# One launch, three edits: a scan's output product begun inside the scan, mix output products that hold two pairs, and a gate's exponential moved into an entry

## The chip, the cores and the metric

The kernel runs on one core of a Trainium2 chip. The metric is the device time of one execution in microseconds. TensorE (PE in the rows, with its weight loads as PEld) multiplies; VectorE (DVE) and ScalarE (ACT) do elementwise work; SyncE (SP) issues the loads from memory. Each engine takes its own instructions in program order and waits on semaphores that other engines raise.

## The reference

One call runs a four-layer network over 256 tokens of width 1024. The first block has two layers. Each multiplies the normalised input by a wide matrix, runs three branches (a gated linear recurrence, a second one, and sparse attention), mixes them with sigmoid gates, multiplies by an output matrix, and follows with a gated feed-forward part. The second block has one layer of pooling and chunked attention and one state-space layer, each followed by 32 experts. Cut to what the change touches:

```python
def hybrid_mixer(...):                       # first block, layers 0 and 1
    ... = split_cols(h @ w_in)
    log_f = logaddexp(log(lbh), log1p(-lbh) + log_sigmoid(hf))      # the forget gate
    o_hg = chunked_gated_linear_attention(silu(hq), -expm1(log_f), hi, log_f)
    ...
    m = g0 * (y_hg @ w_br_hg) + g1 * (y_gla @ w_br_gla) + g2 * (y_nsa @ w_br_nsa)
    return m @ w_out                          # the mix output product

def pooling_layer(...):                       # second block, first layer
    mix = concatenate([a_out, b_out]) @ mix_w_out

def mamba2_mixer(...):                        # second block, second layer
    y = y_diag + y_off + xs * D_skip          # the scan, 32 heads in 8 groups
    g = y * silu(z)                           # 16 tiles of 128 features
    g = g * rsqrt(mean(g * g over a group) + EPS) * norm_w
    return g @ w_out                          # 2048 x 1024: the scan's output product
```

## The kernel before

Activations lie with features on the partitions: 128 features by 256 tokens is a tile, and a vector of width 1024 is 8 tiles. Weights come as a stream of units of 128x1024 (8 blocks of 128x128). A unit takes three steps: SP loads it into `raw`, ACT rounds it into `high` (L312), and DVE takes `low = raw - high` (L315). All three arrays have four slots, so a unit's rounding waits until PE has finished the unit four places earlier (`unit_done`). Every product of an activation, also split into a high and a low part, with a block is three matmuls of 256 columns (`three_products`, L378 to L380), which PE issues about 0.12 us apart. Output tiles come in pairs that share a PSUM bank. DVE's work for a pair stands between the low parts of its units: `units[:-1]`, then the pair, then `units[-1]`.

The program is a chain of stages whose order on each engine is the order in which the code writes it; nothing is planned at run time. Four places matter here.

**Entry** (`Entry`, `project`, and the end of `feed_forward`). The next wide product starts on the unnormalised input while its norm is still computed. The first four pairs of the first block's projections (`hf` twice, `hq` twice) are formed this way; ACT's order is set in `Entry.scalar`. In layer 0 ACT also issues four parameter loads there (L636 to L639).

**Forget gate** (`prepare_hgrn`, L1224). DVE copies `hf` to `dist`; ACT forms Abs, Exp and Ln on it (`log_sigmoid_tail`, L1220 to L1222); DVE forms `c` and `hk` and a second `dist`; ACT takes an Exp and a second Abs, Exp, Ln; DVE forms the gate `hf` (L1265), on which the scan of the first branch begins (L1393). The low parts of the units that PE needs next stand in DVE's queue behind the first half of this chain. PE's next wait on it is before `keep_busy` (L609) in `linear_attention`, released by L1410.

**Mix output product** (`Residual`, L787). The gates' mix is split into high and low two tiles at a time (`split_mix`, L2126), and `tensor_held` (L423) forms the first pair's tiles over blocks 0 to 5 of both tiles, then blocks 6 and 7 of both. The product waits for part k/2 of the split at each even k. After pair j, PE adds the squares of pair j-1 (`add_sums`, L912, or `add_squares`, L658), which need DVE's sum (L821, L823), and in an entry also DVE's weighing and ACT's rounding before ACT's squares (L647). The form serves three products: layers 0 and 1 of the first block, and the pooling layer of the second.

**Scan's end and its product** (`mamba`, L2905). For the last groups of 256 features DVE gates and normalises (L3242), ACT rounds `zh` (L3316) and DVE takes `zl` (L3248), while PE turns sums and spreads them (L3154, L3162) with `keep_busy` matmuls between. The product of 16 input tiles by 8 output tiles is a stage of its own behind it (`residual_product`).

Of the kernel before, what the change touches and what calls it, by code (L numbers as in the profile page):

```python
# [215 lines left out]

def moe_units(w1, w3, w2):
# [165 lines left out]
class Product:  # L383
# [39 lines left out]
    def tensor_held(self, pe, x, ready):  # L423

        b, before, done, tiles = self.pairs[0]
        assert self.kt == BLOCKS and tiles == 2 and self.block0 % BLOCKS == 0
        if before:
            pe.wait_ge(self.banks.read[b], before)
        xh, xl = x
        held = BLOCKS - 2  # L430
        for ks in (range(held), range(held, BLOCKS)):
            for m in range(2):
                i = self.block0 // BLOCKS + m
                if ks[0] == 0:
                    self.units.arrived(pe, i)
                high, low = self.units.halves(i)
                for k in ks:
                    if k % 2 == 0:
                        ready(pe, k // 2)
                    ins = three_products(pe, self.banks.ps[:, self.banks.first + b, m * T:(m + 1) * T],  # L440
                                         (high[:, k * P:(k + 1) * P], low[:, k * P:(k + 1) * P]),
                                         (xh[:, k, :], xl[:, k, :]), k == m == 0, k == BLOCKS - 1, skip_group_check=True)
                if ks[0] == held:
                    ins.then_inc(self.units.ring.unit_done.sem, 1)
# [60 lines left out]
def hybrid_and_moe(nc, stream, const_in, par1_in, lb_in, par2_in, par3_in, ada_in, c_in, bias_in, x_in, out):  # L505
    with ExitStack() as everywhere:
# [282 lines left out]
        class Residual:  # L789
# [3 lines left out]
            def __init__(self, n_units, kt, x, gate=None):  # L793
                self.w, self.n, self.x, self.gate = ring.claim(n_units), n_units, x, gate
                self.prod = Product(self.w, 0, KD, kt, banks)
                self.ready, self.idle = None, 0
# [11 lines left out]
            def unit(self, dve, i):  # L808
                self.w.vector(dve, i)

            def scalar(self, act, j):
                for i in self.prod.units_of(j):
                    self.w.scalar(act, i)
# [47 lines left out]
        class Entry:  # L861
# [103 lines left out]
            def scalar(self, act, res, product):  # L965
# [116 lines left out]
        class Projections:  # L1082
# [78 lines left out]
            def vector(self, dve, p):  # L1161
                name, prod, j = self.pairs[p]
                units = self.units(p)
# [27 lines left out]
        def project(proj, n, entry):  # L1191
# [4 lines left out]
            with new_stage() as block:  # L1196
# [10 lines left out]
                def _(act):  # L1207
                    entry.scalar(act, None, lambda act, j: proj.early_scalar(act, mine[j]))

                @block.vector  # L1210
                def _(dve):
                    entry.vector(dve, None, lambda dve, j: proj.early_vector(dve, mine[j], entry.row_twice()))

# [10 lines left out]
        def prepare_hgrn(layer, proj, n):  # L1224


            c, dist = W[:, 1, :], W[:, 2, :]
# [3 lines left out]
            with new_stage() as block:  # L1231
# [14 lines left out]
                def _(dve):  # L1246
# [5 lines left out]
                    tell(dve.tensor_copy(dist, flat(hf[:, :, :])), to_act)  # L1252
# [9 lines left out]
                    proj.vector(dve, mine[0])  # L1262
# [9 lines left out]
                def _(act):  # L1272
                    log_sigmoid_tail(act, dist, (to_act.sem, to_act.base + 1), to_dve)
                    proj.scalar(act, mine[0])
                    act.wait_ge(to_act.sem, to_act.base + 2)
                    act.activation(flat(hk[:, :, :]), flat(hk[:, :, :]), ACT.Exp)
                    log_sigmoid_tail(act, dist, (to_act.sem, to_act.base + 3), to_dve)
# [857 lines left out]
        def feed_forward(mix, turns, out, w, prod, mods, down, entry, entry2, proj):  # L2135
# [13 lines left out]
            with new_stage() as block:  # L2149
# [32 lines left out]
                def _(act):  # L2182
# [31 lines left out]
                    if proj is not None:  # L2214
                        entry2.scalar(act, down, lambda act, j: proj.early_scalar(act, projected[j]))
# [702 lines left out]
        def mamba(norm):  # L2918
# [193 lines left out]
            sums_at = ps[:, 5, 0:TT * SSM_G].rearrange("p (t g) -> p t g", t=TT)  # L3112
            with new_stage() as block:
# [311 lines left out]
```

## Time and profile before

| | us |
|---|---|
| median of three runs | 2077.39 (2074.11 to 2078.36) |
| the profiled execution | 2070.91 |
| its span in the trace | 2069.1 |
| PE busy | 1986.2 (96%) |
| DVE busy | 1446.2 (70%) |
| ACT busy | 1035.8 (50%) |

The span is the stretch that the trace covers; 1.8 us of the profiled execution lie around it. In the rows a time in front is the start from the span's beginning, the next the duration, and brackets hold the idle time before the instruction on its engine and what ended it. A row may stand for several instructions of one kind ("x2"). Matmuls overlap, so one of 0.28 us is followed by the next after 0.12 us. PEclk is the granted TensorE clock as a part of 2.4 GHz, so 0.50 is 1.2 GHz.

### The profile page before, as it was taken

The page shows a single profiled execution, that of the slowest core. Times are in us where ns is not written, and L with a number is a line of the kernel's source. Part 1 is how long each engine was busy: PE and PEld are TensorE (multiplying, and loading weights), DVE is VectorE, ACT ScalarE, POOL GpSimd, SP SyncE. Part 2 cuts the span into 40 slices and gives each one's busy share as a digit, 9 for nine tenths or more (in the row PEclk, how much of TensorE's full clock was granted, in tenths as well). Part 3 has the DMA queues.
Part 4 walks back from the last instruction along what each step waited for, and adds up shares of the span by engine and source line. Part 5 has one row for each costly group of instructions (what it writes and reads, how often), then busy time and mean ns, then how long its engine had stood idle before and what let it go on. Part 6 is the DMA issues. An engine that isn't in the chain of part 4 may idle for free.

```text
span 2069.1 us, 40471 instructions
## 1 busy us (share of the span) xinstructions
PE 1986.2 (96%) x17190; PEld 1942.8 (94%) x17190; DVE 1446.2 (70%) x2389; ACT 1035.8 (50%) x1480; POOL 8.7 (0%) x17
## 2 busy tenths in 40 slices
PE   7899999999989999999999899999899999999998
PEld 7899999999989899999999889999889999999998
DVE  5867777787578777768756757777759775665554
ACT  5754554544375555545444454444366664444443
POOL 0000000000000000000000000000000000000000
PEclk9999999999999999999999999999999999999999
DMA  6433533697544343348865236788725423365552
GB/s 208 132 114 103 194 113 132 216 321 260 182 143 133 124 158 118 124 173 285 305 203 191 92 109 227 292 310 295 287 90 174 154 94 111 122 202 187 192 193 93
DMA packets 101844, 370.18 MB, mean 179 GB/s; under 512 B 11552, under 2 KB 11936, under 8 KB 101536
## 3 DMA queue, kind: packets, MB, share of 16 engines
q1 hardware_dynamic: 100368, 363.38, 51.7%
q10 hardware_dynamic: 1296, 4.21, 0.6%
q8 instruction: 136, 2.23, 0.4%
q14 instruction: 44, 0.36, 0.1%
HBM read 366.50 MB, written 1.05 MB: 178 GB/s over the span
## 4 chain that ended last, share of the span: by engine, by line
PE 57%; DVE 22%; DMA 9%; ACT 7%; issue 5%; SPq 0%; ACTq 0%; DVEq 0%
PE ps L378 15%; PE ps L380 15%; PE ps L379 15%; DVE low L315 7%; DMA ada_rows<-in_ada 5%; DMA raw<-in_stream 4%; ACT high L312 3%; DVE ada_rows L2107 3%; PE ps L609 1%; DVE sq L3058 1%; PE ps L658 1%; PE ps L2039 1%; PE ps L1599 1%; PE ps L3143 1%; PE ps L912 1%
## 5 line engine op out<-in xcount | busy, mean ns | idle before, releaser
L315 DVE TENSOR_TENSOR low<-raw,high 128x1024 fp32r<-128x1024 f32 x590 | 717.6, 1221 | 368.5 <-ACT high L312 367.5
L378 PE MATMUL ps<-hh,high 128*128 128x256 f32 x2832 | 803.6, 284 | 23.2 <-DVE low L315 16.0
L312 ACT CAST high<-raw 128x1024 fp32r<-128x1024 f32 x590 | 612.7, 1047 | 423.9 <-PE ps L380 324.1
L379 PE MATMUL ps<-hh,low 128*128 128x256 f32 x2832 | 788.4, 278 | 0.0
L380 PE MATMUL ps<-hl,high 128*128 128x256 f32 x2832 | 788.2, 278 | 0.0
L378 PEld LDWEIGHTS ps<-hh,high 128*128 128x128 f32 x2832 | 535.5, 189 | 32.7 <-issue 17.6
L379 PEld LDWEIGHTS ps<-hh,low 128*128 128x128 f32 x2832 | 535.6, 189 | 1.2 <-issue 0.5
L380 PEld LDWEIGHTS ps<-hl,high 128*128 128x128 f32 x2832 | 535.7, 189 | 0.0
L378 PE MATMUL ps<-ffn_high,high 128*128 128x256 f32 x672 | 192.1, 286 | 4.2 <-DVE ffn_low L2126 4.2
L379 PE MATMUL ps<-ffn_high,low 128*128 128x256 f32 x672 | 189.3, 282 | 0.0
L380 PE MATMUL ps<-ffn_low,high 128*128 128x256 f32 x672 | 189.2, 281 | 0.0
L378 PE MATMUL ps<-hidden_high_half,high 128*128 128x256 f32 x512 | 142.6, 279 | 6.2 <-DVE hidden_low_half L2835 6.2
L379 PE MATMUL ps<-hidden_high_half,low 128*128 128x256 f32 x512 | 142.2, 278 | 0.0
L380 PE MATMUL ps<-hidden_low_half,high 128*128 128x256 f32 x512 | 142.1, 278 | 0.0
L2107 DVE SCALAR_TENSOR_TENSOR ada_rows<-ada_rows,c_act 128x1024 f32<-128x1024 f32 x96 | 115.7, 1219 | 35.4 <-DMA ada_rows<-in_ada 35.4
L378 PEld LDWEIGHTS ps<-ffn_high,high 128*128 128x128 f32 x672 | 127.7, 190 | 5.1 <-DVE ffn_low L2126 4.7
L379 PEld LDWEIGHTS ps<-ffn_high,low 128*128 128x128 f32 x672 | 128.9, 192 | 0.2
L380 PEld LDWEIGHTS ps<-ffn_low,high 128*128 128x128 f32 x672 | 128.5, 191 | 0.0
L378 PEld LDWEIGHTS ps<-hidden_high_half,high 128*128 128x128 f32 x512 | 96.9, 189 | 6.8 <-DVE hidden_low_half L2835 6.8
L379 PEld LDWEIGHTS ps<-hidden_high_half,low 128*128 128x128 f32 x512 | 96.9, 189 | 0.0
L380 PEld LDWEIGHTS ps<-hidden_low_half,high 128*128 128x128 f32 x512 | 96.8, 189 | 0.0
L609 PE MATMUL ps<-const 128*128 128x256 f32 x264 | 67.2, 403 | 6.6 <-DVE sq L1410 4.4
(468 smaller groups left out, 2816.6 us busy)
## 6 DMA issues: line engine op xcount, KB each, us to landing
raw<-in_stream SPq DMA_DIRECT2D x590, 512.0 KB, 4.2
ada_rows<-in_ada SPq DMA_DIRECT2D x96, 512.0 KB, 5.4
c_act<-in_c SPq DMA_DIRECT2D x3, 512.0 KB, 4.3
bias<-in_bias ACTq DMA_DIRECT2D x1, 1536.0 KB, 8.7
xT<-in_xT SPq DMA_DIRECT2D x4, 256.0 KB, 5.6
out<-xT SPq DMA_DIRECT2D x4, 256.0 KB, 2.1
par<-in_par ACTq DMA_DIRECT2D x1, 842.0 KB, 11.2
hybrid_const<-in_const ACTq DMA_DIRECT2D x1, 800.0 KB, 5.9
```

The source lines that it names most:

```text
L312: return act.copy(self.high[:, slot, :], self.raw[:, slot, :])
L315: return dve.tensor_tensor(self.low[:, slot, :], self.raw[:, slot, :], self.high[:, slot, :].bitcast(F32), ALU.subtract)
L378: pe.matmul(out, sh, mh, start=start, stop=False, **more)
L379: pe.matmul(out, sl, mh, start=False, stop=False, **more)
L380: return pe.matmul(out, sh, ml, start=False, stop=stop, **more)
L609: pe.matmul(ps[:, bank, 0:T], ones, const[:, 0:T], start=True, stop=True)
L658: ins = pe.matmul(ps[:, bank, t:t + 1], of(k)[:, t * P:(t + 1) * P], ones[:, 0:1], start=(k == t == 0), stop=(k == KD - 1), skip_group_che ...
L912: ins = pe.matmul(ps[:, 4 + t, 0:1], sq[:, k, t * P:(t + 1) * P], ones[:, 0:1], start=(k == 0), stop=(k == KD - 1), skip_group_check=True)
L1599: ins = pe.matmul(ps[:, 4 + i % 2, lo:hi], q_of(i, t), k_of(i, hi - lo), start=True, stop=True)
L2039: ins = pe.matmul(o, vsw[:, s, NSA_G * b + g, half], turned(2 * h + b)[:, (t + s) * P:(t + s + 1) * P], start=False, stop=(odd == b == 1 a ...
L2107: dve.scalar_tensor_tensor(r, r, 1.0, self.c[:, :], ALU.mult, ALU.mult, accum_out=mod[:, row // ADA, row % ADA:row % ADA + 1]) \
L3058: ins = dve.scalar_tensor_tensor(buf[:, m, s:T], acc[:, m * T:(m + 1) * T - s], conv_w[:, SSM_CONV - 1 - s, 2 * j + m:2 * j + m + 1], buf[ ...
```

## The change

**Forget gate's Exp in the entry.** ACT now forms Abs and Exp of `hf` in the entry, between the roundings of the second `hf` pair's units and of the third input part, into `sq`. `prepare_hgrn` starts with Ln, and DVE's copy is gone. DVE takes the first low part of the stage before the second `dist`.

**Mix output products.** Blocks 0 to 5 of both tiles of pairs 0 and 1 come first; then blocks 6, 7 of pair 0; then, as pair 1's turn, blocks 6, 7 of pair 1.

**Scan's output product.** The weight stream carries the first halves of output tiles 0 to 3 as the product's first four units, then their second halves (`halves_first`). Blocks 0 to 7 of those four tiles are formed in the scan: tile 0 ahead of head 30's outputs, tiles 1 to 3 in place of the `keep_busy` matmuls, tile 3 in two parts around the last spread. Rounding and low parts of the four units that follow move into the scan as well. The product's own stage starts with blocks 8 to 11 of those tiles, then 12 to 15 of pair 0, then of pair 1.

```diff
+    def tensor_part(self, pe, x, j, ks, tiles=range(2), ready=None):
...
+        for m in tiles:
+            i = self.block0 // BLOCKS + 2 * j + m
+            if ks[0] == 0:
+                self.units.arrived(pe, i)
+            high, low = self.units.halves(i)
+            for k in ks:
+                if ready is not None and k % 2 == 0:
+                    ready(pe, k // 2)
+                ins = three_products(pe, ...)
+            if ks[-1] == BLOCKS - 1:
+                ins.then_inc(self.units.ring.unit_done.sem, 1)
...
             def tensor(self, pe, j):
-                if j == 0 and self.ready is not None and self.prod.kt == KD:
-                    self.prod.tensor_held(pe, self.x, self.ready)
+                if j < self.halved:
+                    first = [(i, m, range(KD, KD + KD // 2)) for i in range(self.halved if j == 0 else 0) for m in range(2)]
+                    for i, m, ks in first + [(j, m, range(KD + KD // 2, KS)) for m in range(2)]:
+                        self.prod.tensor_half(pe, self.x, i, m, ks, self.ready)
+                elif j < 2 and self.ready is not None and self.prod.kt == KD:
+                    held = range(KD - 2)
+                    for i in range(2 if j == 0 else 0):
+                        self.prod.tensor_part(pe, self.x, i, held, ready=self.ready)
+                    self.prod.tensor_part(pe, self.x, j, range(held.stop, KD), ready=self.ready)
...
                 if res is None:
                     bounds_exponentials(act)
                     late_parameters(act)
+                if beside is not None:
+                    beside(act)
                 self.round(act, c + 2)
...
+        def forget_exponentials(act, proj):
+            done = InOrder(act, act_step)
+            proj.after_read(act, "hf")
+            done(act.activation(dist, flat(hf[:, :, :]), ACT.Abs))
+            done(act.activation(dist, dist, ACT.Exp, scale=-1.0))
...
-                    tell(dve.tensor_copy(dist, flat(hf[:, :, :])), to_act)
                     dve.wait_ge(to_dve.sem, to_dve.base + 1)
...
                     tell(dve.tensor_tensor(flat(hk[:, :, :]), c, flat(hf[:, :, :]), ALU.subtract), to_act)
+                    proj.w.vector(dve, proj.units(mine[0])[0])
                     for h in range(HG_H):
                         ins = dve.tensor_scalar(dist3[:, h, :], c3[:, h, :], lb_now[:, 0, h:h + 1], None, ALU.subtract)
...
-                    log_sigmoid_tail(act, dist, (to_act.sem, to_act.base + 1), to_dve)
+                    tell(act.activation(dist, dist, ACT.Ln, bias=1.0), to_dve)
...
+            def first_half(pe, j, m, ks=range(KD)):
+                def ready(pe, c):
+                    pe.wait_ge(z_split.sem, z_split.base + c + 1)
+                if j == m == 0:
+                    for b in range(2):
+                        pe.wait_ge(z_banks.read[b], z_banks.reads[b])
+                res.prod.tensor_half(pe, res.x, j, m, ks, ready)
...
+                        if hd == SSM_H - 2:
+                            first_half(pe, 0, 0)
                         outputs(hd)
...
-                    keep_busy(pe, 6, 3)
+                    first_half(pe, 0, 1)
                     spread(SSM_G // 2 - 2)
-                    keep_busy(pe, 6, 4)
+                    first_half(pe, 1, 0)
                     variances(SSM_G // 2 - 1)
-                    keep_busy(pe, 6, 4)
+                    first_half(pe, 1, 1, range(KD // 2))
                     spread(SSM_G // 2 - 1)
+                    first_half(pe, 1, 1, range(KD // 2, KD))
```

The order of instructions at three places follows. First DVE at the start of the forget gate's stage, layer 0, before (W holds `c` and `dist`, `low` is a unit's low part, `hv` a projection's result):

```order
L1250 COPY lb_now<-ln_lb 128x4
L1251 COPY lb_now<-ln_1m 128x4
L1252 COPY W<-hf 128x1024
L1254 SCALAR_TENSOR_TENSOR W<-hf,W 128x1024
L1256 TENSOR_SCALAR W<-W,lb_now 128x256 x4
L1258 TENSOR_TENSOR hk<-W,hf 128x1024
L1260 TENSOR_SCALAR W<-W,lb_now 128x256 x4
L315 TENSOR_TENSOR low<-raw,high 128x1024
L1179 COPY hv<-ps 128x2x256
L315 TENSOR_TENSOR low<-raw,high 128x1024
```

And now, with `dist` in `sq`:

```order
L1302 COPY lb_now<-ln_lb 128x4
L1303 COPY lb_now<-ln_1m 128x4
L1305 SCALAR_TENSOR_TENSOR W<-hf,sq 128x1024
L1307 TENSOR_SCALAR W<-W,lb_now 128x256 x4
L1309 TENSOR_TENSOR hk<-W,hf 128x1024
L320 TENSOR_TENSOR low<-raw,high 128x1024
L1312 TENSOR_SCALAR sq<-W,lb_now 128x256 x4
L1221 COPY hv<-ps 128x2x256
L320 TENSOR_TENSOR low<-raw,high 128x1024
L1317 SCALAR_TENSOR_TENSOR hf<-W,lb_now,sq 128x256 x4
```

The copy is gone, and the first `low` stands ahead of the second `dist` instead of behind it.

Next PE in layer 0's mix output product, around its 36th matmul, before (`ffn_high` and `ffn_low` hold the split mix, brackets name the semaphores waited for):

```order
L380 MATMUL ps<-ffn_low,high 128x256
L378 MATMUL ps<-ffn_high,high 128x256 [waits mix_split]
L379 MATMUL ps<-ffn_high,low 128x256
L380 MATMUL ps<-ffn_low,high 128x256
L378 MATMUL ps<-ffn_high,high 128x256
L379 MATMUL ps<-ffn_high,low 128x256
L380 MATMUL ps<-ffn_low,high 128x256
L378 MATMUL ps<-ffn_high,high 128x256 [waits mix_split]
```

And now:

```order
L385 MATMUL ps<-ffn_low,high 128x256
L383 MATMUL ps<-ffn_high,high 128x256 [waits mix_split,unit_split,bank_read1]
L384 MATMUL ps<-ffn_high,low 128x256
L385 MATMUL ps<-ffn_low,high 128x256
L383 MATMUL ps<-ffn_high,high 128x256
L384 MATMUL ps<-ffn_high,low 128x256
L385 MATMUL ps<-ffn_low,high 128x256
L383 MATMUL ps<-ffn_high,high 128x256 [waits mix_split]
```

After blocks 0 to 5 of pair 0, the first row that waits was pair 0's own block 6; it is now pair 1's first block, with its unit and its bank.

Last, PE at the scan's end before, with `seg` the scan's weights, `rstd` the norm's columns and `const` in the idle matmuls:

```order
L3143 MATMUL ps<-seg,xdt 128x256
L3144 MATMUL ps<-seg,xdt 128x128
L3143 MATMUL ps<-seg,xdt 128x256
L3144 MATMUL ps<-seg,xdt 128x128
L609 MATMUL ps<-const 128x256 x3
L3162 MATMUL ps<-const,rstd 128x128 x4
L609 MATMUL ps<-const 128x256 x4
L3154 MATMUL ps<-const,sq 128x1 x8
L609 MATMUL ps<-const 128x256 x4
L3162 MATMUL ps<-const,rstd 128x128 x4
L834 UNCONDITIONAL_BRANCH
```

And now, of the same stretch, the rows around the last variances (`sq`):

```order
L385 MATMUL ps<-z_low,high 128x256
L383 MATMUL ps<-z_high,high 128x256
L384 MATMUL ps<-z_high,low 128x256
L385 MATMUL ps<-z_low,high 128x256
L3221 MATMUL ps<-const,sq 128x1 x8
L383 MATMUL ps<-z_high,high 128x256
L384 MATMUL ps<-z_high,low 128x256
L385 MATMUL ps<-z_low,high 128x256
```

Where the idle matmuls were, rows of the product (`z_high`, `z_low`) stand on both sides of the variances.

## Rows read from the trace of the kernel before

**Rows 1.** The page: busy time of each engine, its share and its instructions.
```profile
PE 1986.2 (96%) x17190; PEld 1942.8 (94%) x17190; DVE 1446.2 (70%) x2389; ACT 1035.8 (50%) x1480; POOL 8.7 (0%) x17
```

**Rows 2.** Waits of the matmul queue: waiter, releaser, total us, times, longest us.
```profile
PE ps L378 <- DVE low L315: 31.8, 16, 10.3
...
PE ps L609 <- DVE sq L1410: 4.4, 4, 1.9
```

**Rows 3.** Timeline of PE: start us, us, engine, line, operation, tiles, idle before.
```profile
62.92 0.55 PE L378 MATMUL ps<-hh,high 128*128 128x256 f32 x1 [5.14 <-DVE low L315]
...
77.43 2.42 PE L609 MATMUL ps<-const 128*128 128x256 f32 x10 [0.22 <-DVE sq L1410]
...
602.51 0.55 PE L378 MATMUL ps<-hh,high 128*128 128x256 f32 x1 [6.36 <-DVE low L315]
...
616.68 2.42 PE L609 MATMUL ps<-const 128*128 128x256 f32 x10 [0.34 <-DVE sq L1410]
```

**Rows 4.** Timeline of ACT, layer 0: entry and first-branch gate.
```profile
39.62 0.64 ACTq L639 DMA_DIRECT2D par<-in_par  x1
...
42.27 1.99 ACT L312 CAST high<-raw 128x1024 fp32r<-128x1024 f32 x2
...
49.02 0.63 ACT L1149 ACTIVATE hq<-hq 128x512 f32<-128x512 f32 x1 [0.95 <-DVE hq L1158]
...
52.17 1.28 ACT L1221 ACT_TABLE_LOAD   x1
...
55.84 1.06 ACT L1222 ACTIVATE W<-W 128x1024 f32<-128x1024 f32 x1
```

**Rows 5.** Timeline of DVE and ACT, layer 1 entry.
```profile
577.15 0.68 DVE L1158 TENSOR_TENSOR hf<-ps,stat 128x512 f32<-128x512 f32 x1
...
581.83 2.00 ACT L312 CAST high<-raw 128x1024 fp32r<-128x1024 f32 x2
```

**Rows 6.** Timeline of layer 0's mix output product, three engines.
```profile
345.18 1.28 DVE L2126 SCALAR_TENSOR_TENSOR ffn_low<-hog,ffn_high 128x512 fp32r<-128x512 f32 x2
...
345.92 0.47 PE L378 MATMUL ps<-ffn_high,high 128*128 128x256 f32 x1 [2.09 <-DVE ffn_low L2126]
...
351.24 2.00 ACT L312 CAST high<-raw 128x1024 fp32r<-128x1024 f32 x2 [6.45 <-PE ps L380]
...
355.48 0.63 ACT L647 ACTIVATE sq<-xT 128x512 f32<-128x512 f32 x1
...
357.16 0.94 PE L912 MATMUL ps<-const,sq 128*128 128x1 f32 x8
```

**Rows 7.** Stretches: us, busy (instructions) of PE, PEld, DVE, ACT, POOL; PEclk; DMA.
```profile
148.80:152.20 3.40, 3.40 (x44) 2.75 (x44) 3.33 (x10) 3.36 (x5) 0.00 (x0) 1.00 0.27 106
...
345.97:349.39 3.42, 3.42 (x17) 3.42 (x18) 0.49 (x1) 0.00 (x0) 0.00 (x0) 0.52 0.41 153
...
349.39:352.80 3.41, 3.41 (x31) 3.41 (x31) 0.48 (x1) 1.56 (x2) 0.00 (x0) 0.99 0.00 0
```

**Rows 8.** Timeline of the second block's mix output product, ACT and PE.
```profile
1196.03 2.00 ACT L312 CAST high<-raw 128x1024 fp32r<-128x1024 f32 x2 [5.08 <-PE ps L380]
...
1199.16 0.63 ACT L647 ACTIVATE sq<-xT 128x512 f32<-128x512 f32 x1 [1.13 <-DVE xT L823]
...
1201.95 0.94 PE L658 MATMUL ps<-const,sq 128*128 128x1 f32 x8
```

**Rows 9.** Timeline of the scan's end and its output product, DVE and PE.
```profile
1711.90 0.68 DVE L3213 SCALAR_TENSOR_TENSOR hT<-hT,ps 128x512 f32<-128x512 f32 x1
...
1730.23 1.22 DVE L315 TENSOR_TENSOR low<-raw,high 128x1024 fp32r<-128x1024 f32 x1 [0.28 <-ACT high L312]
...
1748.73 0.95 PE L658 MATMUL ps<-const,sq 128*128 128x1 f32 x8
```

**Rows 10.** Groups of PE from 1711.82 to 1726.04: form, count, busy, mean, idle before.
```profile
L609 PE MATMUL ps<-const 128*128 128x256 f32 x22 | 6.0, 421 | 0.0
...
L3143 PE MATMUL ps<-seg,xdt 128*128 128x256 f32 x4 | 1.9, 566 | 2.6 <-DVE seg L3207 2.6
```

More of the change, by code:

```diff
@@ L214, in stream_hybrid, with halves_first @@
     return [parts[name] for name, n in UNITS1]
+def halves_first(units):
+    return units[[0, 2, 4, 6, 1, 3, 5, 7] + list(range(8, len(units)))]
 def moe_units(w1, w3, w2):
@@ L421, in after_read @@
         eng.wait_ge(self.read(j), self.pairs[j][1] + 1)
[L423 to L427, printed above, removed]
+    def tensor_part(self, pe, x, j, ks, tiles=range(2), ready=None):
+        b, before, done, _ = self.pairs[j]
+        assert self.kt == BLOCKS and self.pairs[j][3] == 2 and self.block0 % BLOCKS == 0
+        if before and ks[0] == tiles[0] == 0:
             pe.wait_ge(self.banks.read[b], before)
@@ L429, in tensor_held @@
         xh, xl = x
[L430 to L444, printed above, removed]
+        for m in tiles:
[6 more added lines that the diff above has]
+                    ready(pe, k // 2)
+                ins = three_products(pe, self.banks.ps[:, self.banks.first + b, m * T:(m + 1) * T],
+                                     (high[:, k * P:(k + 1) * P], low[:, k * P:(k + 1) * P]),
+                                     (xh[:, k, :], xl[:, k, :]), k == m == 0, k == BLOCKS - 1, skip_group_check=True)
+            if ks[-1] == BLOCKS - 1:
+                ins.then_inc(self.units.ring.unit_done.sem, 1)
@@ new lines, in halve, with tensor_half @@
+    def halve(self, pairs):
+        self.halved = pairs
+        for j in range(pairs):
+            b, before, done, tiles = self.pairs[j]
+            self.pairs[j] = (b, before, self.units.done(2 * pairs + 2 * j + 1), tiles)
+    def tensor_half(self, pe, x, j, m, ks, ready):
+        b, before, done, _ = self.pairs[j]
+        assert self.kt == 2 * BLOCKS and self.block0 == 0
+        if before and ks[0] == m == 0:
+            pe.wait_ge(self.banks.read[b], before)
+        xh, xl = x
+        unit = 2 * self.halved * (ks[0] // BLOCKS) + 2 * j + m
+        if ks[0] % BLOCKS == 0:
+            self.units.arrived(pe, unit)
+        high, low = self.units.halves(unit)
+        for k in ks:
+            i = k % BLOCKS
+            if k % 2 == 0:
+                ready(pe, k // 2)
+            ins = three_products(pe, self.banks.ps[:, self.banks.first + b, m * T:(m + 1) * T],
+                                 (high[:, i * P:(i + 1) * P], low[:, i * P:(i + 1) * P]),
+                                 (xh[:, k, :], xl[:, k, :]), k == m == 0, k == self.kt - 1, skip_group_check=True)
+        if ks[-1] % BLOCKS == BLOCKS - 1:
+            ins.then_inc(self.units.ring.unit_done.sem, 1)
@@ L795, in __init__ @@
                 self.prod = Product(self.w, 0, KD, kt, banks)
-                self.ready, self.idle = None, 0
+                self.ready, self.idle, self.halved = None, 0, 0
             def sync(self, sp):
@@ L963, in tensor, with scalar @@
                     product(pe, j, u, None, None)
-            def scalar(self, act, res, product):
+            def scalar(self, act, res, product, beside=None):
                 if res is None:
@@ L3112, in mamba @@
             sums_at = ps[:, 5, 0:TT * SSM_G].rearrange("p (t g) -> p t g", t=TT)
+            reads = list(banks.reads)
+            banks.turn = 0
+            res = Residual(16, KS, (zh, zl), gate(1, 0))
+            res.prod.halve(2)
+            res.halved = 2
+            def first_half(pe, j, m, ks=range(KD)):
[5 more added lines that the diff above has]
+                res.prod.tensor_half(pe, res.x, j, m, ks, ready)
             with new_stage() as block:
@@ L3169, in _ @@
                     for b in range(4):
-                        pe.wait_ge(banks.read[b], banks.reads[b])
+                        pe.wait_ge(banks.read[b], reads[b])
                     group(0)
@@ L3276, in _ @@
                     gated(KS - 1)
+                    res.w.vector(dve, 0)
                     normalise(2)
@@ L3284, in _ @@
                         rest_of_z(g)
+                    for i in (2, 3):
+                        res.w.vector(dve, i)
                 @block.scalar
@@ L3335, in _ @@
                     square_z(SSM_G - 1)
+                    res.w.scalar(act, 0)
                     round_z(2)
                     deviations(3)
+                    res.w.scalar(act, 1)
                     round_z(3)
+                    for i in (2, 3):
+                        res.w.scalar(act, i)
             inner.close()
             def z_ready(pe, c):
-                if c == 0:
+                if c == SSM_G // 2:
                     pe.wait_ge(y_read.sem, y_read.base)
-                    for b in range(2):
-                        pe.wait_ge(z_banks.read[b], z_banks.reads[b])
                 pe.wait_ge(z_split.sem, z_split.base - SSM_G + c + 1)
-            res = Residual(16, KS, (zh, zl), gate(1, 0))
             res.ready = z_ready
```

28 lines of the change are left out of this document (17 added, 11 removed).

## The prediction

> **What bounds the kernel now.** Read the page first: PE is busy 96% of the span [rows 1], so an edit pays only where it removes a wait of PE, or matmuls that stand on PE's way to the end. The waits of PE come next: the largest group is for low parts of weight units, 31.8 us in 16 waits [rows 2]. The timeline of PE then says where. In the first block the low part that follows the forget gate costs 5.14 us at 62.92 in layer 0 and 6.36 us at 602.51 in layer 1. Soon after, PE waits for the scan's first exponents, 0.22 us at 77.43 and 0.34 us at 616.68 [rows 3]: there DVE and PE arrive nearly together, so DVE's chain, not the wait before, decides what an earlier low part is worth. Last come the stretches with the granted clock, and the timelines of the three output products.
>
> **The forget gate's Exp in the entry.** In the stage, from the end of ACT's last Silu on hq (49.02 + 0.63 = 49.65) to the end of the first Ln (55.84 + 1.06 = 56.90) pass 7.25 us [rows 4]: DVE's copy, Abs, a table load of 1.28, Exp (Abs and Exp have the Ln's shape, 1.06), another load, the Ln. Afterwards a load and the Ln are left, 2.36 with its start. Saved: 4.9 us.
>
> The entry pays for it. In layer 0 ACT issues its last parameter load until 40.26 (39.62 + 0.64). Abs, load and Exp then take 3.5 us with two semaphore steps, and two roundings of half a cast's width, 0.53 each, follow, so the casts that began at 42.27 [rows 4] begin near 44.85, 2.6 late. PE was waiting for these units and waits 2.6 longer. In layer 1 ACT is free sooner: Abs can start when hf is written, 577.15 + 0.68, the roundings at 581.45, the casts at 582.5 instead of 581.83 [rows 5], 0.7 late.
>
> In the stage the low part ahead of the second `dist` delays the second Abs, Exp, Ln by one step, 1.22 by duration and 1.14 from start to start. So the scan begins 4.9 - 2.6 - 1.1 = 1.2 us earlier in layer 0 and 4.9 - 0.7 - 1.1 = 3.1 in layer 1. PE gains more on the low part (its 5 and 6 us waits go), but then waits about 2 us longer in front of L609. I count what DVE gains, 1.2 + 3.1 = **4.3 us**. Bounds: 0 (the new waits at L609 bring a slower clock, below) and 8.9, if PE's own gain counted (11.5 less the 2.6 in layer 0's entry).
>
> In that 7.25 two loads and one Exp run from 52.17 to 55.84, 3.67 us [rows 4], just the sum of their durations. The Trainium skill, "ScalarE: Activation LUTs", section "What ACT_TABLE_LOAD costs", adds a drain of about 1.38 us to every switch; the trace has no room for one. By the page each entry would be 1.4 us later and the edit worth 2.8 less; I go by the rows.
>
> **Mix output products.** What is to be covered is the wait of 2.09 us at 345.92, once in each layer. It ends 0.06 after the first of two L2126 (345.18, half of 1.28) [rows 6], which is the third part of the split: block 4 of pair 0's first tile. That block stands at the same place after the edit, and pair 1 only behind it; the fourth part lands at 346.46, long before block 6 is due. So the edit covers nothing. It does move pair 0's end: 36 matmuls of pair 1 come in front of its last blocks, at about 0.117 us each.
>
> Now the squares. Before, ACT's first cast after PE's unit began at 351.24 and the squares were done at 355.48 + 0.63 = 356.11 [rows 6], 5.1 us after the unit (its last matmul about 0.2 before the cast). PE had pair 1, 48 matmuls, and met the squares ready at 357.16. Afterwards PE has only 18 matmuls, 2.1 us, between that unit and `add_sums`, and the cast, low part, sum, weighing and rounding in between depend on the unit. It stands idle 5.1 + 0.1 - 2.1 = 3.05 us, in each layer. Pair 2 and its units queue behind. In the pooling layer nothing is weighed: cast at 1196.03, squares done at 1199.16 + 0.63 = 1199.79, 3.95 us after the unit; PE met them at 1201.95 [rows 8]. Afterwards 3.95 + 0.1 - 2.1 = 1.95 us idle. Together 3.05 x 2 + 1.95 = **8.05 us lost**. Bounds: 0, if later waits of the entry shrink as much, and 8.05 plus the clock.
>
> The clock: after the 2.09 us wait the granted clock is 0.52 for 3.4 us, in which 17 matmuls ran where the next 3.4 us, at 0.99, hold 31 [rows 7]; 14 x 0.11 = 1.5 us. After the 1.9 us wait of L609 (148.80) it is 1.00 [rows 2, 7]. So a 3.05 us idle may bring 0 to 1.5 each; I take 1.0, nearer to the longer wait, for **2.0 us** in the two layers, and 0 for the pooling layer.
>
> **Scan's output product.** From 1711.82 to 1726.04 PE has 11 idle-filling matmuls (22 passes), 6.0 us busy and some 5.7 from start to start, and waits 2.6 us for DVE; the outputs L3143, slowed to a mean of 566 ns by a stretch at half clock, should give 0.5 more, an estimate [rows 10]. The 96 early matmuls, 11.2 us at 0.117, can fill all of these 8.8 us. New waits take some back. The first part needs both z banks, whose last reader ends at 1711.90 + 0.68 [rows 9]: 0.8. The parts are longer (2.8 us each) than what they replace, so the last normalisation comes about 1.5 us later; behind it stand ACT's casts and DVE's low parts of the product's units 6 and 7. The first low part after the norm, at 1730.23 [rows 9], becomes unit 6's near 1731.7 and ends at 1732.9, while PE, through blocks 8 to 11 of tiles 0 and 1, is there at 1731.6: 1.3 us. Unit 8's cast waits for pair 0's squares: 0.4. The moved casts and low parts stand in idle time of ACT and DVE; SP's loads follow the low parts and only become earlier. The new order of the weight stream is made on the host. Gain: 8.8 - 2.5 = 6.3, **6.4** by the other way, adding PE's work up to pair 2 (1742.9 against 1748.73 + 0.81 = 1749.54 [rows 9], rounded). Bounds: 2 to 8.8, the lower if units 6 and 7 come 4 us later.
>
> **The sum.** -4.3 + 8.05 + 2.0 - 6.4 = -0.65 us. Against the profiled execution's own 2070.91 (span 2069.1) that is 2070.3; the median of the runs is 6.5 above that execution, and the same difference gives 2076.7.
>
> **The rivals.**
>
> *Slower: the clock falls at every new wait.* Place: the two idles of 3.05, the pooling layer's 1.95, and the waits of about 2.2 in front of L609 in both layers. Price 1.5 each, 7.5 instead of 2.0: -4.3 + 8.05 + 7.5 - 6.4 = +4.85, 2082.2. It decides if waits of 2 us suffice: 2.09 did, 1.9 did not [rows 6, 7]. 13%.
>
> *Faster: the loss in the entries is taken back.* PE waits later in the same entries too, for low parts. If DVE and ACT, idle in the new gap, got ahead, those waits would shrink. At most some 2.3 us per layer: -0.65 - 4.6 = -5.3, 2072.1. Against it: these low parts follow from the norm, which starts from the last squares, so they move with PE. 13%.
>
> *Faster: the held pairs do cover the waits,* as they would if the fourth part were the late one: -4.3 - 4.2 - 6.4 = -14.9, 2062.5. Against it: PE restarts on the third part [rows 6]. 6%.
>
> *The scan's part is worth only its lower bound,* because units 6 and 7 come late: +3.7, 2081.1. It is inside the same class, 10%.
>
> **How the numbers follow.** About 0.2% (4.15 us) is what a measurement of this kernel can tell from no change. The forecast has 58% and the scan rival 10%, both within 0.2%: 0.68. Faster: 13 + 6, 0.19. Slower: 0.13. The range runs from 2070.8, past the first faster rival, to 2082.2, the slower one; it leaves out the covered waits and little else. The likeliest case's own range is 2074 to 2079.
>
> **What would show it.** In the new trace: at 62.92 and 602.51 no wait above 1 us, and about 2 us in front of L609's `keep_busy` in both layers; the scan L1393 earlier by 1.2 and 3.1 us against the stage's start in before; PE's 2.09 us waits at the third split part unchanged, new waits of 3 us for squares in front of the first `add_sums` of both layers and 2 us in the pooling layer; PEclk near 0.5 behind them or not; between the scan's last heads and the product no wait above 1.5 us, and pair 2 some 6.4 us sooner. I am wrong if there is no wait for those squares, or if the scan's product starts pair 2 less than 3 us sooner.

## The result and the profile after

The changed kernel is slower. Its median was 2081.86 us where before had 2077.71 in the same session: ratio 1.0024 [1.0013, 1.0034]; the medians differ by +4.15 us, and the ratio gives 5.0. Timed once more, beside other kernels, it came to 1.0008 [0.9993, 1.0023], where no change can be told. The forecast was -0.65.

The profiled execution took 2079.34 us, span 2077.5, against 2070.91 and 2069.1. The 8.4 between the spans are not the effect: 3.9 of them lie in one stretch of layer 0 (191.4 us for 187.4), where the pace of the matmuls differs between executions of one kernel (last section). So parts are compared by stretches of the trace, and totals by the runs.

The page's first line after, where PE has 5.5 us more for fewer instructions [rows 1]:

```profile
PE 1991.7 (96%) x17168; PEld 1948.0 (94%) x17168; DVE 1445.5 (70%) x2387; ACT 1035.9 (50%) x1480; POOL 8.7 (0%) x17
```

The waits of PE's queue in the changed kernel (waiter, releaser, total us, times, longest):

```profile
PE ps L383 <- DVE low L320: 28.9, 16, 10.4
PE ps L640 <- DVE sq L1462: 7.6, 4, 1.9
PE ps L952 <- ACT sq L678: 5.7, 2, 2.9
...
PE ps L383 <- DVE ffn_low L2178: 4.2, 2, 2.1
```

L320 is L315 of before, L640 is L609, L952 is the sums of squares in the layers and L689 (in the next rows) in the other products. The waits for low parts fell by 2.9 us and those of L640 grew by 3.2 [rows 2]. The third row is new: 5.7 us for squares, in the two layers. The last is the wait that the mix part should have covered, and it stands unchanged at 2.1.

PE's timeline in the order of time: layer 0's gate and mix output product, layer 1's gate, the pooling layer's output product, the scan's:

```profile
68.25 0.36 PE L383 MATMUL ps<-hh,high 128*128 128x256 f32 x1 [0.80 <-DVE low L320]
...
76.04 1.78 PE L640 MATMUL ps<-const 128*128 128x256 f32 x7 [1.90 <-DVE sq L1462]
...
345.62 0.58 PE L383 MATMUL ps<-ffn_high,high 128*128 128x256 f32 x1 [2.09 <-DVE ffn_low L2178]
...
360.01 1.05 PE L952 MATMUL ps<-const,sq 128*128 128x1 f32 x8 [2.83 <-ACT sq L678]
...
604.84 0.36 PE L383 MATMUL ps<-hh,high 128*128 128x256 f32 x1 [0.42 <-DVE low L320]
...
613.43 0.36 PE L383 MATMUL ps<-hh,high 128*128 128x256 f32 x1 [1.80 <-DVE low L320]
...
621.21 1.08 PE L640 MATMUL ps<-const 128*128 128x256 f32 x3 [1.89 <-DVE sq L1462]
...
1216.66 1.05 PE L689 MATMUL ps<-const,sq 128*128 128x1 f32 x8 [1.73 <-ACT sq L678]
...
1748.91 0.38 PE L383 MATMUL ps<-z_high,high 128*128 128x256 f32 x1 [1.04 <-DVE low L320]
...
1758.56 0.36 PE L383 MATMUL ps<-z_high,high 128*128 128x256 f32 x1 [0.42 <-DVE low L320]
```

The waits of 5.14 and 6.36 at the gate [rows 3] are gone, and 1.90 and 1.89 stand in front of L640; the 1.80 at 613.43, for a later low part, is new too. At 345.62 PE still waits 2.09 for the third split part, and at 360.01 it waits 2.83 for squares that it met ready before [rows 6].

What such a wait costs shows in three stretches that hold the mix output product: in each layer from DVE's third split part (345.18 in [rows 6]) to the first matmul of the entry's late product, and in the pooling layer from the product's first matmul to the first of the expert block's entry. The columns are those of [rows 7]. Before:

```profile
345.18:396.84 51.66, 48.95 (x408) 48.49 (x409) 33.62 (x55) 25.33 (x33) 0.00 (x0) 0.97 0.49 164
884.12:935.69 51.57, 49.28 (x409) 48.81 (x409) 33.64 (x55) 25.33 (x33) 0.00 (x0) 0.97 0.47 164
1190.97:1222.05 31.08, 29.44 (x243) 28.62 (x243) 17.87 (x29) 13.62 (x18) 0.00 (x0) 1.00 0.41 135
```

and after:

```profile
344.88:401.19 56.31, 51.19 (x408) 50.52 (x409) 33.67 (x55) 25.24 (x33) 0.00 (x0) 0.94 0.44 150
890.21:948.32 58.11, 52.67 (x409) 51.95 (x409) 33.73 (x55) 25.25 (x33) 0.00 (x0) 0.91 0.43 146
1203.39:1238.22 34.83, 31.99 (x242) 30.64 (x243) 17.67 (x29) 13.61 (x18) 0.00 (x0) 0.95 0.36 121
```

The same matmuls take 4.7, 6.5 and 3.8 us longer, 14.9 together. PE's idle in front of the squares is half of it (2.83, 2.92 in layer 1, 1.73: 7.5). The other half is nearly all granted clock: (1 - PEclk) times the length is the time lost to it, 1.5 + 1.5 + 0 = 3.1 us before and 3.4 + 5.2 + 1.7 = 10.3 after, 7.2 more. Shorter stretches show where that lies, behind the new waits of layer 0 and layer 1, and in the pooling layer behind its new wait and later:

```profile
362.40:365.80 3.40, 3.40 (x19) 3.40 (x18) 2.62 (x7) 1.80 (x3) 0.00 (x0) 0.50 0.84 275
905.28:912.10 6.82, 6.82 (x32) 6.82 (x33) 5.52 (x9) 2.98 (x4) 0.00 (x0) 0.51 0.46 157
1216.66:1220.00 3.34, 3.34 (x28) 3.34 (x29) 2.84 (x5) 2.21 (x3) 0.00 (x0) 1.00 0.83 287
1232.90:1236.30 3.40, 3.40 (x11) 2.87 (x10) 1.15 (x5) 0.28 (x3) 0.00 (x0) 0.51 0.44 154
```

In the layers the clock is at its lower level, 1.2 GHz, behind the new waits: 1.7 us are lost in layer 0 and 3.4 in layer 1, 5.1 together. The pooling layer's 1.7 do not belong to the change: the clock is whole behind the new wait at 1216.66, and what is lost at 1232.90 stands behind an idle of 0.88 us that before has as well. Before loses as much, outside its stretch, 11 us behind the end of it:

```profile
1233.45:1236.85 3.40, 3.40 (x18) 3.40 (x18) 2.85 (x11) 0.21 (x1) 0.00 (x0) 0.51 0.01 2
```

### The profile page after: what moved, and what is told of

Same layout as the page of the kernel before. It is cut to its first block, busy times and chain, and to the rows that moved or that the text cites. A ratio compares the mean times of both kernels' runs of the same rounds, so it can differ in the third digit from the quotient of the medians.

```text
span 2077.5 us, 40433 instructions
## 1 busy us (share of the span) xinstructions
PE 1991.7 (96%) x17168; PEld 1948.0 (94%) x17168; DVE 1445.5 (70%) x2387; ACT 1035.9 (50%) x1480; POOL 8.7 (0%) x17
## 4 chain that ended last, share of the span: by engine, by line
PE 71%; DVE 15%; ACT 7%; issue 4%; DMA 2%; SPq 0%; ACTq 0%; DVEq 0%
PE ps L383 20%; PE ps L385 19%; PE ps L384 19%; DVE low L320 5%; ACT high L317 3%; DMA raw<-in_stream 2%; PE ps L640 2%; DVE ada_rows L2159 1%; DVE sq L3111 1%; PE ps L689 1%; PE ps L1602 1%; PE ps L1651 1%; PE ps L2091 1%; PE ps L952 1%; PE ps L3210 1%
## 5 line engine op out<-in xcount | busy, mean ns | idle before, releaser
L320 DVE TENSOR_TENSOR low<-raw,high 128x1024 fp32r<-128x1024 f32 x590 | 718.0, 1222 | 373.6 <-ACT high L317 372.3
L640 PE MATMUL ps<-const 128*128 128x256 f32 x242 | 65.3, 422 | 9.8 <-DVE sq L1462 7.6
```

The source lines that it names most:

```text
L320: return dve.tensor_tensor(self.low[:, slot, :], self.raw[:, slot, :], self.high[:, slot, :].bitcast(F32), ALU.subtract)
L640: pe.matmul(ps[:, bank, 0:T], ones, const[:, 0:T], start=True, stop=True)
```

## The experiments

Theory 1: the mix part is the loss, half by its idles and half by the slower clock behind them, and the other two parts give what was forecast. Rival: the mix part costs its idles alone, and the rest is lost behind the forget gate's new waits. A ratio is to before in the same session, with its 95% interval; 0.0010 is 2.1 us.

### Each part alone

The kernel without the mix part:

```diff
-elif j < 2 and self.ready is not None and self.prod.kt == KD:
-    held = range(KD - 2)
-    for i in range(2 if j == 0 else 0):
-        self.prod.tensor_part(pe, self.x, i, held, ready=self.ready)
-    self.prod.tensor_part(pe, self.x, j, range(held.stop, KD), ready=self.ready)
+elif j == 0 and self.ready is not None and self.prod.kt == KD:
+    for ks in (range(KD - 2), range(KD - 2, KD)):
+        self.prod.tensor_part(pe, self.x, j, ks, ready=self.ready)
```

> The changed kernel with its mix part undone: only pair 0's first product is held, as before; the forget gate's Exp in the entry and the scan's early product stay. Theory 1 (the mix part is the loss: 7.5 us idle of PE in front of the first sums of squares and some 7 us of half clock behind it, while the other two parts gave what was forecast): 10 to 12 us faster than before, about 2066.5. Rival (the mix part cost only what its idles say, 8 us, and the rest of the loss lies in new half-clock stretches behind the forget gate's new waits at L640): 4 to 6 us faster than before, about 2072.5.

Measured: 0.9941 [0.9925, 0.9956], -12.3 us, median 2066.25. Its three stretches:

```profile
346.43:396.50 50.07, 47.35 (x408) 46.90 (x409) 33.66 (x55) 25.32 (x33) 0.00 (x0) 1.00 0.50 169
881.38:932.97 51.59, 49.48 (x408) 49.00 (x409) 33.66 (x55) 25.31 (x33) 0.00 (x0) 0.97 0.49 164
1186.30:1218.72 32.42, 31.51 (x243) 30.34 (x243) 17.86 (x29) 13.60 (x18) 0.00 (x0) 0.95 0.40 130
```

In sum they are those of before again, 134.1 us for 134.3, against 149.3 in the changed kernel. The clock fell at other places than in before: in layer 0 it stayed at 1.00 behind the same wait for the third split part.

The mix part alone, put into the kernel before (`tensor_part` and the lines with a minus above):

> The kernel before with the mix part alone: two pairs held, two blocks of each behind all the others. Theory 1: 13 to 15 us slower, about 2092, with PE idle 2.8 to 3.1 us in front of the first sums of both layers and 1.7 to 2 in the pooling layer, and half clock behind all three. Rival (idles alone): 8 us slower, about 2086. The forecast on record (idles and 1 us of clock in each layer): 10 slower, 2088.

Measured: 1.0085 [1.0067, 1.0102], +17.7. PE's two waits in layer 0 and the three stretches of this kernel:

```profile
348.48 0.39 PE L378 MATMUL ps<-ffn_high,high 128*128 128x256 f32 x1 [2.09 <-DVE ffn_low L2127]
361.21 1.03 PE L913 MATMUL ps<-const,sq 128*128 128x1 f32 x6 [2.92 <-ACT sq L645]
```

```profile
347.74:404.22 56.48, 50.86 (x408) 50.14 (x409) 33.75 (x55) 25.24 (x33) 0.00 (x0) 0.94 0.43 150
893.95:950.31 56.36, 50.91 (x409) 50.26 (x409) 33.75 (x55) 25.25 (x33) 0.00 (x0) 0.94 0.44 150
1206.14:1240.66 34.52, 31.79 (x242) 30.43 (x243) 17.68 (x29) 13.61 (x18) 0.00 (x0) 0.95 0.39 122
```

So the loss comes with the mix part, wherever it is put: +13.1 us in these stretches. The whole kernel is slower by 14 to 21 us by the interval, where theory 1 gave 13 to 15; what is lost outside the stretches is not located. Behind the 2.09 us wait of layer 0 and behind the waits for squares of layers 0 and 1:

```profile
348.48:351.88 3.40, 3.40 (x29) 3.40 (x30) 0.55 (x1) 0.00 (x0) 0.00 (x0) 1.00 0.41 154
361.60:368.40 6.80, 6.80 (x33) 6.80 (x34) 5.13 (x8) 2.95 (x5) 0.00 (x0) 0.51 0.45 154
907.90:914.70 6.80, 6.80 (x34) 6.80 (x34) 5.03 (x8) 2.89 (x5) 0.00 (x0) 0.50 0.48 155
```

Here the first wait cost no clock at all, and the wait for squares 3.4 us in each layer: this loss needs no earlier one in front of it.

The forget gate's part alone (`forget_exponentials`, its call in the entries, the shorter `prepare_hgrn`):

> The kernel before with the forget gate's part alone. Forecast and theory 1: 4.3 to 5 us faster, about 2073, with the scan of layer 0 begun 1.2 to 1.4 us and that of layer 1 3.1 to 3.8 us sooner. Rival (the new waits of 1.8 us at L640 bring half clock, 1.5 us each, and what is won is lost behind them): 0 to 2 us faster, 2076 to 2078.

Measured: 0.9985 [0.9970, 1.0000], -3.1. The scan's early product alone (`halve`, `tensor_half`, the halves of the weight stream):

> The kernel before with the scan's early product alone. Forecast and theory 1: 6.4 to 6.9 us faster, about 2071. Rival (its units come late or the stretches after it are slower): 2 to 4 us faster, about 2075.

Measured: 0.9965 [0.9952, 0.9979], -7.3. Together -10.4, and -12.3 when in one kernel. The rival falls by the kernel without the mix part, which is 9 to 16 us faster by its interval where the rival gave 4 to 6. The gate's part alone does not decide: its interval, 0 to 6 us, holds the forecast and its rival's 0 to 2. The scan's part, 4.4 to 10, is as forecast. The mix part on top of the two costs 17.2 us by the ratios (1.0024 against 0.9941), 15.2 in the stretches.

### The squares taken later

```diff
-    if j:
-        self.add_sums(pe, j - 1)
+    if j >= 2:
+        self.add_sums(pe, j - 2)
 ...
+self.add_sums(pe, KD // 2 - 2)
```

(shortened; the same in the pooling layer's product)

> The changed kernel, with the sums of squares of the output products taken one pair later (pair 0's behind pair 2, pair 1's and pair 2's behind pair 3). If the mix part's loss is the wait for squares and the half clock behind it, it goes wholly: no wait in front of the first sums, and the time of the kernel without the mix part, 2066 (2064 to 2069). Rival (the held pair 1 itself hurts, by its late tail and the units behind it): 2073 or more, with a new wait in pair 2 or at its units.

Measured: 0.9970 [0.9958, 0.9982], -6.2, 2071.24: between the two. PE's waits in layer 0:

```profile
345.89 0.39 PE L383 MATMUL ps<-ffn_high,high 128*128 128x256 f32 x1 [2.09 <-DVE ffn_low L2184]
...
357.78 0.36 PE L383 MATMUL ps<-ffn_high,high 128*128 128x256 f32 x1 [0.46 <-DVE low L320]
361.57 0.39 PE L383 MATMUL ps<-ffn_high,high 128*128 128x256 f32 x1 [0.73 <-DVE low L320]
```

The wait for squares is gone, and two smaller ones for pair 2's low parts stand in its place, with one of 0.54 for the entry's input behind them. The stretches come to 139.6 us, 9.7 below the changed kernel and 5.5 above the one without the mix part; 3.9 of the 5.5 are these new waits in the layers and one of 0.46 in the pooling layer. So theory 1 holds for most, and its rival for a part: a held pair 1 brings pair 2 on before its weights are ready.

### More blocks held

As the last, with `held = range(KD - 4)`:

> As the one with later sums, and four blocks of each tile of the two pairs held instead of two, so that 24 matmuls of pair 0's second tile and pair 1 (from 36, 2.8 us at least) stand in front of block 4, which waits for the third part. If PE's 2.09 us there can be covered by pair 1's blocks: the 2.09 waits of both layers go, and the half clock behind them with them, 4 to 7 us below the kernel with later sums, 2059 to 2062. Rival (the wait comes back elsewhere, at pair 2's low parts, since DVE and ACT set the pace there): no faster than the one with later sums, about 2066.

Measured: 0.9915 [0.9900, 0.9930], -17.7, 2059.73, as forecast. No 2.09 us wait is left in either layer, and the layers' stretches are 48.0 us each at PEclk 1.00.

Then four blocks of pair 0 alone, with the squares where they were:

```diff
-    for ks in (range(KD - 2), range(KD - 2, KD)):
+    for ks in (range(KD - 4), range(KD - 4, KD)):
```

> The kernel without the mix part (forget gate's and scan's part stay), with four blocks of pair 0's tiles held instead of two, no pair 1 and the sums where they were. 12 matmuls of pair 0's second tile, 1.4 us, then stand in front of block 4. If the wait for the third part is what can be covered: 0.7 us of the 2.09 remain, in each layer, and the half clock behind may go too, 3 to 6 us below the kernel without the mix part (2066.3), 2060 to 2063. Rival (what is won is waited for at the last blocks, the weight units or the first low parts): 2065 to 2067.

Measured: 0.9912 [0.9890, 0.9935], -18.3, 2061.16. Its wait and its stretches:

```profile
345.67 0.39 PE L383 MATMUL ps<-ffn_high,high 128*128 128x256 f32 x1 [0.73 <-DVE ffn_low L2176]
```

```profile
344.93:393.84 48.91, 46.81 (x398) 46.34 (x397) 33.74 (x55) 25.47 (x33) 0.00 (x0) 1.00 0.51 173
881.44:930.06 48.62, 46.33 (x397) 45.84 (x397) 33.74 (x55) 25.47 (x33) 0.00 (x0) 1.00 0.51 174
1183.98:1215.06 31.08, 29.45 (x242) 28.61 (x243) 17.87 (x29) 13.84 (x18) 0.00 (x0) 1.00 0.39 136
```

Of the 2.09 us 0.73 are left, as worked out, and no clock is lost behind them. One line with another number beats both the kernel before and the changed one. With four blocks of pair 1's first tile added to it:

> As the one with four blocks of pair 0 held, with four blocks of pair 1's first tile in front of block 4 as well, 24 matmuls in all, 2.8 us, and the sums where they were. No 2.09 us wait. Between pair 0's unit and the first sums stand 36 matmuls, 4.2 us, where the squares need 5.1: about 0.9 us idle in each layer, none in the pooling layer. Theory: 2060 to 2063, the same as with pair 0 alone. Rival (every matmul of pair 1 in front of pair 0's end delays the units of pair 2): 2064 to 2067, with waits for low parts in pair 2.

Measured: 0.9921 [0.9901, 0.9940], median 2064.25, which is in the rival's range. But neither the 2.09 us wait nor the 0.9 us expected in front of the sums nor the rival's waits for low parts in pair 2 are there. The layers' stretches are shorter still, 47.6 us, and the pooling layer's longer, 33.7; in all the same. By their intervals the three kernels cannot be told apart.

### The wait filled

The changed kernel with matmuls that do nothing in front of the first sums, so that PE isn't idle but starts nothing sooner:

```diff
+    if j == 1 and res.prod.kt == KD:
+        keep_busy(pe, 6, 5)      # 3 in the pooling layer
     if j:
         self.add_sums(pe, j - 1)
```

> The changed kernel, with idle-filling matmuls in front of the first sums of squares (5 in each layer, 3 in the pooling layer, about 0.55 us each), so that PE is not idle there but starts nothing sooner. If the half clock behind these waits is part of the loss, its time comes back: 4 to 9 us faster than the changed kernel, 2073 to 2078, and no half clock in the 7 us behind the three places. Rival (the loss is the wait alone, or units that come late): the time of the changed kernel, 2081 to 2083.

> The changed kernel with filled waits once more. If the half clock behind the waits is part of the loss: 4 to 6 us below the changed kernel of the same session (in the two profiles the stretch from the third split part to the entry's late product was 1.6 to 3.3 us shorter in each layer than in the changed kernel). Rival (the time of the filled wait comes back later): within 1 us of it.

Measured: 1.0021 [1.0009, 1.0033] and 0.9997 [0.9983, 1.0011], where the changed kernel had 1.0024 and, in the second's session, 1.0008 (1.7 us above before, not the 3 to 5 expected):

> The changed kernel once more, timed on the same chip as the one with filled waits: 3 to 5 us above before, 2081 to 2083. Its third profile: the matmuls between 404 and 592 us at 113.5 to 117.5 ns, as it falls.

The stretches did what theory 1 says. The second filled kernel's, and the places behind its two filled waits (some 0.7 us of idle is left in front of each), are

```profile
344.60:399.68 55.08, 51.80 (x419) 50.66 (x419) 33.56 (x55) 25.15 (x33) 0.00 (x0) 0.97 0.45 153
884.00:939.04 55.04, 51.85 (x418) 50.70 (x419) 33.55 (x55) 25.15 (x33) 0.00 (x0) 0.97 0.45 154
1195.05:1228.54 33.49, 31.43 (x248) 30.09 (x249) 17.67 (x29) 13.61 (x18) 0.00 (x0) 1.00 0.39 126
```

```profile
359.67:366.50 6.83, 6.83 (x59) 6.83 (x59) 6.05 (x10) 3.93 (x5) 0.00 (x0) 1.00 0.52 161
899.23:906.00 6.77, 6.77 (x60) 6.77 (x60) 5.99 (x10) 4.05 (x6) 0.00 (x0) 1.00 0.44 157
```

The stretches sum to 143.6 us, 5.6 below the changed kernel, with no clock lost but that behind the old 2.09 us wait. The same holds in every profile: behind the wait for squares the clock fell in both layers in all five profiles that have it unfilled (three of the changed kernel, the mix part alone, and the one below with the pooling layer's wait alone filled; 3.4 us lost at nine places, 1.7 at one), and at none of the six places of the three profiles that have it filled. Yet in the whole kernel filling gave 0.6 and 2.3 us, less than the runs can tell, and not the 4 to 9 and 4 to 6 that were forecast. As much was lost again in the experts: from their entry's late product to the end of the wait for the hidden halves the two filled kernels took 281.3 and 279.8 us, the changed kernel 273.4, 275.6 and 274.5. So the filling was split:

> The changed kernel with filled waits in the two layers only. If half clock is part of the loss: the stretches from the third split part to the late product take 55 us as in both profiles with all waits filled (57.7 in the changed kernel), and since nothing is put in front of the experts, the stretch from the expert block's late product to the wait for the hidden halves stays at the 272.6 to 275.7 us of all kernels without filling: 4 to 5 us below the changed kernel, 2076 to 2077. Rival (filling in the layers slows the experts' weight stream too): 280 us there and no gain, 2080 to 2082.

> The changed kernel with the wait of the pooling layer alone filled. If that filling is what made the experts' weight stream slow in both profiles with all waits filled (280 to 281 us, 290 GB/s against 297): 280 us there, and 4 to 6 us slower than the changed kernel, 2085 to 2087. If those two were chance: 273 to 276 there, and the changed kernel's time or 1 us less, 2080 to 2082.

Measured: 1.0015 [1.0004, 1.0026] with the layers filled, and 1.0024 [1.0010, 1.0037] with the pooling layer filled. The experts' stretch took 282.1 and 277.9 us; in the twelve profiles without filling 272.6 to 275.7. The first missed its forecast and came out as its rival; the second lies between its two.

Late weights explain only a part. ACT's wait for them over that stretch was 97.6 us with the layers filled and 82.7 to 88.9 in the changed kernel's three profiles, but 82.3 in the first kernel with all waits filled, whose stretch was as long. In all seven profiles of the changed kernel, filled or not, the wait for the hidden halves ended between 1508.4 and 1512.6, whether the stretch had begun at 1228.5 or at 1238.2. Why PE gains nothing there by coming sooner, these runs don't show. It stays open, and with it whether the clock's share, plain in the stretches, can be had back in the whole time by filling.

### The changed kernel once more

> The changed kernel once more, for a second profile. In the first one the matmuls of layer 0's first expert-free block, between 404 and 592 us, followed each other every 117.8 ns where those of before took 113.4. If that pace is chance of an execution: 113 to 114 ns over most of that stretch this time, and a span that differs by the difference, 3 us. If the change causes it: 117.8 again.

Measured: 2078.35 us, span 2076.5 (one run). Two pieces of that stretch, in the first profile and in this one:

```profile
410.40:450.40 40.00, 40.00 (x342) 40.00 (x342) 31.37 (x41) 17.73 (x20) 0.00 (x0) 1.00 0.91 325
450.40:490.40 40.00, 40.00 (x342) 40.00 (x341) 33.60 (x45) 19.23 (x23) 0.00 (x0) 1.00 0.95 322
```

```profile
412.00:452.00 40.00, 40.00 (x355) 40.00 (x355) 30.52 (x40) 17.47 (x20) 0.00 (x0) 1.00 0.90 310
452.00:492.00 40.00, 40.00 (x342) 39.83 (x341) 33.36 (x43) 18.69 (x23) 0.00 (x0) 1.00 0.93 330
```

One kernel, one place, PE never idle, granted clock 1.00: 342 matmuls in 40 us, or 355. From the late product to the next block's first wait it is 191.4 us in the first profile, 188.7 here, and 187.0 in the kernel without the mix part. The third profile of the changed kernel has 342 in both pieces and 191.3 us. The change doesn't set the pace: the forget gate's part alone took 191.2 us there, and the changed kernel with the pooling layer's wait filled 186.7. What sets it no row shows.

## Why the prediction was wrong

**Forget gate: right.** The waits at 62.92 and 602.51 fell to 0.80 and 0.42, and 1.9 us appeared in front of L640 in both layers. By PE's first matmul behind the scan's exponents (L640 for L609) the scan begins 1.4 us sooner in layer 0 (77.43 to 76.04), and in layer 1 it stands 4.5 later where PE entered the block 8.3 late (592.56 for 584.28), so 3.8 sooner; forecast were 1.2 and 3.1. Alone the part gave -3.1 for a forecast of -4.3, with an interval of 0 to -6.2, so its size is not pinned down. A little was lost behind the wait in layer 1, where I counted no slower clock: the same work behind L640 took 72.66 us at PEclk 0.98, against 71.31 at 1.00 before. In the changed kernel's three profiles the clock fell at four of the six waits of this kind, 1.7 us each.

```profile
621.21:693.87 72.66, 70.76 (x734) 66.97 (x734) 56.06 (x86) 41.90 (x47) 2.01 (x3) 0.98 0.37 120
```

**Mix, the idles: right.** The 2.09 us waits stayed. PE waits 2.83 and 2.92 us for squares, forecast 3.05, and 1.73 in the pooling layer, forecast 1.95: 7.5 for 8.05.

**Mix, the clock: the step that failed.** "I take 1.0, nearer to the longer wait, for 2.0 us in the two layers, and 0 for the pooling layer." In the two layers it is 5.1 us by the changed kernel's first profile (1.7 and 3.4), and 6.8 by its second and third and with the mix part alone (3.4 in each layer). My bound of 1.5 came from a single row pair behind a 2.09 us wait, where the clock was back after 3.4 us [rows 7]; behind the new waits it stayed down for twice as long at nine places of ten. The 0 for the pooling layer is not settled: behind its wait of 1.7 to 1.8 us the clock fell in two of five profiles. That the idle brings the clock down is shown by filling it, which took the loss away at all six places. The Trainium skill, "TensorE: Matmul & The Clock Gate", section "A second HAM failure mode: psum-queue depth-cycling", tells of a kernel in which short idles of PE between groups of matmuls come often enough to send the clock back and forth. Here one drop needed no other: with the mix part alone the clock fell behind 2.92 us of idle without having fallen at the 2.09 us before it.

**Scan: right.** From DVE's last update of `hT` to pair 2 it was 1749.54 - 1711.90 = 37.6 us [rows 9] and is 1758.56 - 1727.86 = 30.7, 6.9 less for a forecast of 6.4 (its second way, 1749.54 - 1742.9, makes 6.6); alone it gave -7.3. The new waits are 1.04 at unit 6 (forecast 1.3) and 0.42 at unit 8 (0.4).

**The sum.** -3.1 for the gate, -7.3 for the scan and +14.9 for the mix part make +4.5; +4.15 was measured (5.0 by the ratio). With the forecast's 10.05 for the mix part it would have been -0.4. That the first profile's 14.9 fits so well is in part luck: it holds 1.7 us of the pooling layer that aren't the change's, and lacks 1.7 in layer 0 that the other profiles have.

The first rival, the clock that falls at every new wait, was priced at +4.85, near what was measured, but not by its mechanism: five waits at 1.5 us each were counted, and the two longest cost up to 3.4 each, the others 1.7 or nothing in most profiles. That its sum agrees is luck. I gave it 13% because 1.9 us of wait had left the clock at 1.00 at L609 [rows 7]. That was one execution: in the kernels without the mix part, with it alone and with the gate's part alone the same wait of 1.9 us is followed by a loss of 1.7. A single row could not show such a wait to be free, and the rival's chance should have been the larger.

## What to carry to other kernels

Holding work back behind a late operand also brings the next step on the dependent chain nearer: count how many matmuls stand between a unit's end and the first one that needs what the other engines make of it. Hold in front of exactly the block that waits: two blocks more of pair 0 did more here than the second pair. And price each new idle of PE with the slower clock behind it, read from more than one profile: the same wait lost 1.7 us in one execution and nothing in another.

## What was not expected of the hardware

At full granted clock the matmuls of 256 columns ran at two paces, 113.4 and 117.8 ns from start to start, each for tens of microseconds, and the pace changed between executions of one kernel: 342 or 355 matmuls in 40 us. Over a stretch of 190 us the profiles lie up to 4.7 us apart (186.7 to 191.4). That much of a difference between two single profiles says nothing. The Trainium skill, "TensorE: Matmul & The Clock Gate", section "Back-to-back issue gap", gives 262 cycles for 256 columns at full clock as the gap of an isolated matmul, 109 ns at 2.4 GHz by my estimate; neither pace is that.

Matmuls that only fill a wait kept the clock up behind it, and in four profiles of four the experts' stretch, some 20 us behind the filling in the pooling layer and hundreds behind that in the layers, took 3 to 8 us more. No row shows the link.
